# A two-layer attention and expert trunk: the heads of its first attention placed between weight units, with a rearranged router

## The diff under test

The first layer gets an order of its own. Its projection stages are loaded as queries, keys and values of heads 0 to 3, then those of heads 4 to 7 (`STAGES0`). A head's scores, transposes and output are issued between quarters of the units that follow; heads 0 to 3 stand between the projection units, heads 4 to 7 between the last projection units and the first two of W_O. The second stage of queries and of keys is computed in products 256 columns wide instead of pairs of 512 and 256. The two layers' bias vectors are written to DRAM separately. The router's first half of transposes moves into the last W_O unit, its count products are reordered, the filler products (`keep_busy`) become fewer and wider, and the gather reads `xn` in fp32 instead of the pair `xg_hi`, `xg_lo`.

```diff
+STAGES0 = (0, 2, 4, 1, 3, 5)
+STAGES1 = (0, 1, 2, 3, 4, 5)
...
+            def replicate(layer):
+                base, heads = BIAS[layer]
+                pool.wait_ge(biasv_ok, layer + 1)
+                dst = bass.AP(bias_dram[:].tensor, base, [[REL, P], [P * REL, heads], [1, REL]])
+                pool.dma_start(dst, relT[layer].unsqueeze(1).broadcast_to([P, heads, REL])).then_inc(bias_out[layer], 16)
...
+            pool.wait_ge(bias_out[0], 16)
+            load_strips(1, 0, 0, DA_HEADS // 2)
+            load_strips(2, 0, DA_HEADS // 2, DA_HEADS // 2)
+            replicate(1)
+            power(2, head_rstd[:, 0:DA_HEADS])
+            power(3, head_rstd[:, DA_HEADS:])
             pool.wait_ge(sc_ok, PAIRS)
-            load_strips(2, 1, 0, 8)
+            pool.wait_ge(bias_out[1], 16)
+            load_strips(3, 1, 0, 8)
...
 # scalar engine
+            def head_pT(j):
+                if j == 0:
+                    act.wait_ge(bias_out[0], 16)
+                act.wait_ge(pT_mm, j + 1)
+                if j >= 2:
+                    act.wait_ge(o_mm, j - 1)
+                act.activation(pT[:, j % 2, 0, :], ps[:, 6, 0:384], ACT.Copy).then_inc(pT_ok, 1)
+            def head_out(j):
+                act.wait_ge(o_mm, j + 1)
+                own = ps[:, 7, (j % 2) * SEQ:(j % 2 + 1) * SEQ]
+                act.activation(xn[:, :, j * P:(j + 1) * P], own.rearrange("p (t e) -> p t e", t=TT), ACT.Copy)
+                if j >= 1:
+                    act.wait_ge(o_ok, j)
+                for t in range(TT):
+                    last = act.activation(ff[:, t * P:(t + 1) * P], own[:, t * P:(t + 1) * P],
+                                          ACT.Square, accum_out=head_ss[:, 2 * j + t:2 * j + t + 1])
+                last.then_inc(o_ok, 1)
...
+            def first_layer(at, wo):
+                def gain(k):
+                    return gcol[:, 32:33]
+                hi(at + 2)
+                hi(at + 3)
+                hi(at + 4)
+                act.wait_ge(lam_dot, 1)
+                act.activation(lam[:, 2:4], lam[:, 0:2], ACT.Exp).then_inc(lam_exp, 1)
+                act.wait_ge(ld_rout, 16)
+                act.activation(rout_hi[:], rout[:], ACT.Copy).then_inc(rout_hi_ok, 1)
+                hi(at + 5)
+                hi(at + 6)
+                hi(at + 7)
+                exponents(0, 0)
+                v_chunk(0, at, 4, place=2)
+                hi(at + 8)
+                exponents(1, 1)
+                head_pT(0)
+                hi(at + 9)
+                exponents(2, 2)
+                head_out(0)
+                head_pT(1)
+                hi(at + 10)
+                exponents(3, 3)
+                head_out(1)
+                head_pT(2)
+                hi(at + 11)
+                head_out(2)
+                head_pT(3)
+                hi(wo)
+                head_out(3)
+                hi(wo + 1)
+                exponents(4, 4)
+                hT_high(1, gain, range(KT // 2))
+                act.wait_ge(bias_out[1], 16)
+                v_chunk(0, at, 5, place=5)
+                exponents(5, 5)
+                head_pT(4)
+                hi(wo + 2)
+                head_out(4)
+                exponents(6, 6)
+                head_pT(5)
+                head_out(5)
+                exponents(7, 7)
+                head_pT(6)
+                hi(wo + 3)
+                head_out(6)
+                head_pT(7)
+                head_out(7)
+                hT_high(1, gain, range(KT // 2, KT))
...
-                    last = act.activation(xg_hi[:, t, cols], xn[:, t, cols], ACT.Copy, scale=rstd[:, t:t + 1])
-                last.then_inc(xg_hi_ok, 1)
+                    last = act.activation(xn[:, t, cols], xn[:, t, cols], ACT.Copy, scale=rstd[:, t:t + 1])
+                last.then_inc(xg_ok, 1)
...
 # tensor engine
+                    if turn and k == 1:
+                        transpose_input(5, range(KT // 2))
...
+            def narrow_part(at, b, kh, m):
+                h, l = unit(at, 4)
+                o, cols = ps[:, b + m // 2, (m % 2) * SEQ:(m % 2 + 1) * SEQ], slice(m * P, (m + 1) * P)
+                for k in range(4):
+                    kk = 4 * kh + k
+                    mm = mm3(o, h[:, k, cols], l[:, k, cols], hT_hi[:, kk, :], hT_lo[:, kk, :],
+                             kk == 0 and m % 2 == 0, kk == KT - 1 and m % 2 == 1)
+                if m == 3:
+                    mm.then_inc(units_used, 1)
+            def rows_part(at, b, kh, k):
+                h, l = unit(at, 4)
+                kk = 4 * kh + k
+                for t in range(TT):
+                    mm = mm3(ps[:, b + t, :], tok(hT_hi, kk, t), tok(hT_lo, kk, t), h[:, k, :], l[:, k, :],
+                             kk == 0, kk == KT - 1)
+                if k == 3:
+                    mm.then_inc(units_used, 1)
+            def head_scores(j):
+                if j >= 1:
+                    pe.wait_ge(sc_ok, j)
+                for m in range(2):
+                    rows = slice(m * DH, (m + 1) * DH)
+                    pe.matmul(ps[:, 4 + m, 0:256], qk[rows, j, P:2 * P], qk[rows, 8 + j, :], start=True, stop=True)
+                    last = pe.matmul(ps[:, 4 + m, 256:384], qk[rows, j, 0:P], qk[rows, 8 + j, 0:P], start=True, stop=True)
+                last.then_inc(sc_mm, 1)
+            def head_transposes(j):
+                pe.wait_ge(pr_ok, j + 1)
+                if j >= 1:
+                    pe.wait_ge(pT_ok, j)
+                for i in range(3):
+                    last = pe.transpose(ps[:, 6, i * P:(i + 1) * P], s[:, j % 2, 0, i * P:(i + 1) * P], ident)
+                last.then_inc(pT_mm, 1)
+            def head_output(j):
+                pe.wait_ge(pT_ok, j + 1)
+                if j >= 2:
+                    pe.wait_ge(o_ok, j - 1)
+                cols, p = slice(j * P, (j + 1) * P), pT[:, j % 2, 0, :]
+                o0, o1 = (ps[:, 7, (j % 2) * SEQ + t * P:(j % 2) * SEQ + (t + 1) * P] for t in range(TT))
+                pe.matmul(o0, p[:, 256:384], v[:, 0, cols], start=True, stop=True)
+                pe.matmul(o1, p[:, 0:128], v[:, 0, cols], start=True, stop=False)
+                pe.matmul(o1, p[:, 128:256], v[:, 1, cols], start=False, stop=True).then_inc(o_mm, 1)
...
+            def first_layer(at, wo):
+                first_units()
+                inverse_roots(0)
+                pe.wait_ge(biasv_ok, 2)
+                pair_unit(at + 2, 4, 0, 0, rrow_last=True)
+                pair_unit(at + 3, 4, 0, 1)
+                pe.wait_ge(qk_ok, 1)
+                for k in range(4):
+                    rows_part(at + 4, 0, 0, k)
+                pe.wait_ge(qk_ok, 2)
+                head_scores(0)
+                for k in range(4):
+                    rows_part(at + 5, 0, 1, k)
+                head_scores(1)
+                for m in range(3):
+                    narrow_part(at + 6, 2, 0, m)
+                head_transposes(0)
+                narrow_part(at + 6, 2, 0, 3)
+                head_scores(2)
+                narrow_part(at + 7, 2, 1, 0)
+                pe.wait_ge(v_ok, 1)
+                head_output(0)
+                for m in range(1, 3):
+                    narrow_part(at + 7, 2, 1, m)
+                head_transposes(1)
+                narrow_part(at + 7, 2, 1, 3)
+                head_scores(3)
+                narrow_part(at + 8, 0, 0, 0)
+                head_output(1)
+                for m in range(1, 3):
+                    narrow_part(at + 8, 0, 0, m)
+                head_transposes(2)
+                narrow_part(at + 8, 0, 0, 3)
+                narrow_part(at + 9, 0, 1, 0)
+                head_output(2)
+                for m in range(1, 3):
+                    narrow_part(at + 9, 0, 1, m)
+                head_transposes(3)
+                narrow_part(at + 9, 0, 1, 3)
+                pe.wait_ge(qk_ok, 3)
+                rows_part(at + 10, 2, 0, 0)
+                head_output(3)
+                for k in range(1, 4):
+                    rows_part(at + 10, 2, 0, k)
+                pe.wait_ge(qk_ok, 4)
+                head_scores(4)
+                for k in range(3):
+                    rows_part(at + 11, 2, 1, k)
+                pe.wait_ge(xn_ok, 1)
+                transpose_input(1, range(KT // 2))
+                rows_part(at + 11, 2, 1, 3)
+                head_scores(5)
+                wait_hT(1, KT // 2 - 1)
+                rows_part(wo, 0, 0, 0)
+                head_transposes(4)
+                rows_part(wo, 0, 0, 1)
+                head_scores(6)
+                rows_part(wo, 0, 0, 2)
+                pe.wait_ge(v_ok, 2)
+                head_output(4)
+                rows_part(wo, 0, 0, 3)
+                head_transposes(5)
+                rows_part(wo + 1, 2, 0, 0)
+                head_scores(7)
+                rows_part(wo + 1, 2, 0, 1)
+                head_output(5)
+                rows_part(wo + 1, 2, 0, 2)
+                head_transposes(6)
```

(145 more changed lines are left out.)

338 lines of the change are left out of this document (128 added, 210 removed).

## The program it belongs to

```python
def diff_attention(h, w_qkv, w_o, lq1, lk1, lq2, lk2, subln_g, t5_table, layer_idx):
    q, k, v = jnp.split(h @ w_qkv, 3, axis=-1)
    q = q.reshape(B, S, DA_HEADS, 2, DA_HEAD_DIM)      # 8 heads, two maps of 64
    ...
        p = (_masked_softmax_map(qb[..., 0, :], kb[..., 0, :], bias, allowed, scale)
             - lam * _masked_softmax_map(qb[..., 1, :], kb[..., 1, :], bias, allowed, scale))
        outs.append(jnp.einsum('bhqk,bkhe->bqhe', p.astype(v.dtype), vb))
    o = jnp.concatenate(outs, axis=1)
    o = rmsnorm(o, subln_g, SUBLN_EPS) * (1.0 - lam_init)
    return o.reshape(B, S, D_MODEL) @ w_o
...
def moe_swiglu(h, router, w_gate_up, w_down):
    logits = (hf @ router).astype(jnp.float32)
    top_vals, top_idx = lax.top_k(logits, TOP_K)       # 2 of 8
    gates = jax.nn.softmax(top_vals, axis=-1)
    ...
    for e in range(N_EXPERTS):
        y = y + combine[:, e:e + 1] * swiglu(hf, w_gate_up[e], w_down[e])
...
def reference(...):
    for i in range(DEPTH):                             # DEPTH = 2
        h = rmsnorm(x, attn_norm[i])
        x = x + (diff_attention(h, ...) if i % 2 == 0 else chunk_attention(h, ...))
        h = rmsnorm(x, ffn_norm[i])
        x = x + (swiglu(h, ...) if i % 2 == 0 else moe_swiglu(h, ...))
    return rmsnorm(x, final_norm)
```

## Baseline

| what | value |
|---|---|
| time, median of 3 | 1439.93 us (1439.44 to 1440.95) |
| the profiled execution | time 1437.22 us, span 1435.2 us |
| TensorE matmul busy | 1396.0 us, 97% |
| VectorE, ScalarE busy | 1129.9 us, 940.5 us |
| mean granted clock of TensorE | 0.989 |
| read from HBM | 432.26 MB |

### Profiler output for the unedited kernel

The page is one execution under the profiler, slowest core; times in us unless marked ns, Lnnn a source line. Parts: engine busy times, 40 slices in busy tenths (PEclk is TensorE's granted clock), DMA queues, the critical chain, the costliest instruction groups (busy, mean ns, idle before and its releaser), DMA issues.

```text
span 1435.2 us, 18960 instructions
## 1 busy us (share of the span) xinstructions
PE 1396.0 (97%) x6622; PEld 1158.8 (81%) x6622; DVE 1129.9 (79%) x944; ACT 940.5 (66%) x868; POOL 61.3 (4%) x74
## 2 busy tenths in 40 slices
PE   9979999999989999999999999999999999999996
PEld 7858788878878788888888888888888888888885
DVE  6657544547557788888888888988888888888897
ACT  5366434344385577777777777777777777777774
POOL 2001000000012200000000000000000000001000
PEclk9989999999999899999999999999999999999999
DMA  9906677754524699999999999999999999999993
GB/s 353 381 6 205 230 238 246 265 178 171 178 87 149 239 396 394 385 396 375 372 386 386 374 379 394 370 372 395 376 371 384 390 362 393 394 361 388 396 395 123
DMA packets 200702, 453.32 MB, mean 316 GB/s; under 512 B 7553, under 2 KB 30274, under 8 KB 200658
## 3 DMA queue, kind: packets, MB, share of 16 engines
q1 hardware_dynamic: 193280, 426.27, 81.4%
q0 software_dynamic: 7168, 26.38, 4.8%
q10 hardware_dynamic: 210, 0.08, 0.0%
HBM read 432.26 MB, written 20.45 MB: 315 GB/s over the span
## 4 chain that ended last, share of the span: by engine, by line
PE 72%; issue 16%; DVE 2%; ACT 2%; POOL 1%; DMA 0%; POOLq 0%; DVEq 0%; ACTq 0%
PE ps L804 22%; PE ps L806 22%; PE ps L805 22%; PE ps L910 2%; PE ps L1128 1%; PE ps L911 1%; DVE w_lo L1290 1%; POOL qk L488 1%; DMA y_rows<-v 0%; PE ps L1092 0%; PE ps L1021 0%; ACT s L559 0%; PE ps L828 0%; PE ps L962 0%; ACT w_hi L506 0%
## 5 line engine op out<-in xcount | busy, mean ns | idle before, releaser
L1290 DVE TENSOR_TENSOR w_lo<-raw,w_hi 128x2048 fp32r<-128x2048 f32 x399 | 909.7, 2294 | 186.2 <-ACT w_hi L506 185.2
L506 ACT ACTIVATE w_hi<-raw 128x2048 fp32r<-128x2048 f32 x399 | 765.0, 1921 | 286.0 <-PE ps L806 229.5
L804 PE MATMUL ps<-w_hi,hT 128*128 128x512 f32 x1200 | 475.7, 396 | 3.8 <-DVE hT L1611 2.6
L806 PE MATMUL ps<-w_hi,hT 128*128 128x512 f32 x1200 | 468.8, 391 | 0.0
L805 PE MATMUL ps<-w_lo,hT 128*128 128x512 f32 x1200 | 467.8, 390 | 0.0
L804 PEld LDWEIGHTS ps<-w_hi,hT 128*128 128x128 f32 x1200 | 225.8, 188 | 50.1 <-DVE hT L1611 2.8
L806 PEld LDWEIGHTS ps<-w_hi,hT 128*128 128x128 f32 x1200 | 225.5, 188 | 48.3
L805 PEld LDWEIGHTS ps<-w_lo,hT 128*128 128x128 f32 x1200 | 226.0, 188 | 44.7
L804 PE MATMUL ps<-w_hi,aT_hi 128*128 128x512 f32 x528 | 205.8, 390 | 1.5 <-DVE aT_lo L1508 1.4
L806 PE MATMUL ps<-w_hi,aT_lo 128*128 128x512 f32 x528 | 205.5, 389 | 0.0
L805 PE MATMUL ps<-w_lo,aT_hi 128*128 128x512 f32 x528 | 205.4, 389 | 0.0
(11 more groups left out here) (201 smaller groups left out, 755.4 us busy)
## 6 DMA issues: line engine op xcount, KB each, us to landing
raw<-in_moe_w_gate_up SPq DMA_DIRECT2D x224, 1024.0 KB, 8.1
raw<-in_moe_w_down SPq DMA_DIRECT2D x112, 1024.0 KB, 7.4
raw<-in_dense_w_gate_up SPq DMA_DIRECT2D x22, 1024.0 KB, 6.3
raw<-in_chunk_w_qkv SPq DMA_DIRECT2D x12, 1024.0 KB, 5.1
raw<-in_diff_w_qkv SPq DMA_DIRECT2D x11, 1024.0 KB, 19.5
raw<-in_dense_w_down SPq DMA_DIRECT2D x11, 1024.0 KB, 4.9
y_rows<-qk POOLq DMA_DIRECT2D x9, 512.0 KB, 6.9
raw<-in_diff_w_o SPq DMA_DIRECT2D x4, 1024.0 KB, 15.2
```

The lines of the kernel that those rows point to most:

```text
L506: act.activation(w_hi[:, at.split, :], raw[:, at.raw, :], ACT.Copy).then_inc(hi_ready, 1)
L804: pe.matmul(o, hi_a, hi_b, start=start, stop=False)
L806: return pe.matmul(o, lo_a, hi_b, start=False, stop=stop)
L1290: dve.tensor_tensor(w_lo[:, at.split, :], raw[:, at.raw, :], w_hi[:, at.split, :].bitcast(F32), ALU.subtract).then_inc(lo_ready, 1)
```

## Timing with the edit

The edit hardly moved the run time (+0.42%).

| | before | changed |
|---|---|---|
| time, median | 1439.93 us (1436.43 to 1441.30, 11 runs) | 1445.46 us (1442.41 to 1448.36, 11 runs) |
| ratio to before | | 1.0042 (95% interval 1.0032 to 1.0051) |
| span of the profiled execution | 1435.2 us | 1442.8 us |
| mean granted clock | 0.989 | 0.989 |

What follows compares the result with a forecast made beforehand. The change was taken to act on two stretches where TensorE isn't fed, the first attention and the router, with savings moving the end one for one: 1439.9 - 3 - 4 = 1433 us, range 1424 to 1441.

Steps and rivals of the forecast that it cites:

- What the weave can win: First attention, 82 to 118 us: weaving heads between projection quarters wins at most the 17 us of gaps and clock.
- What is given back: First layer: bare tail 8 us, head 7's chain about 3, VectorE and ScalarE some 3; net for the weave -3 us.
- the bare tail: Behind head 7, TensorE has nothing left while squares, power, norm products, transposes and hi/lo split run; estimated 8 us.
- head 7's chain: Head 7's scores-to-transposes chain gets three quarters of a unit and lacks about 3 us.
- queues: VectorE and ScalarE, near 80% loaded in the weave, cost some 3 us more, with a clock falling in the tail.
- the narrow products cost what the pairs did: First layer's projection: narrow query and key units cost what the paired ones did, so no arithmetic is removed.
- The router: Second attention's transposes to gather's end, 16 us: earlier transposes, shorter VectorE path, 16 fp32 matmuls for 32; net -4 us.
- The way to the other side: Weave's in-order queues stall at every head, clock low, bare tail 8 us, slow fp32 gather: near 1445 us; slower 0.13.

## Looking back

### Why the prediction was wrong

The forecast was 1433 us, 3 us less from weaving the first attention into the weight units and 4 us less from the router; the time was 1445.46 us, ratio 1.0042 to before. The main cause is the order of the instructions on VectorE and ScalarE in the woven first layer. An instruction that TensorE needed soon stood behind one that was not due, in two places. In the changed kernel, the probabilities of heads 5 and 7 put ahead of the weight splits took 8.5 us off; lambda's exponential and the router's rounding put two weight units later took off 6.6; both together 15.8 (1429.8 us, ratio 0.9932), which turns the loss into a gain. These three figures compare ratios to the kernel before; in the traces the first layer alone became 6.7, 4.5 and 13.1 us shorter, and with both edits it is 3.5 us shorter than before the change, about the 3 us that had been forecast for the weave.

- **What the weave can win: 17 us, right.** In the kernel before, TensorE's stretch from the third projection unit to the end of W_O took 114.3 us, 11.5 of them waits for other engines and 6.8 lost to the clock, 18.3 in all. For the four early heads it was won whole: 50 to 100 us shows 50.00 us busy at a clock of 1.00.
- **What is given back: 14 us forecast, about 26 measured. This step failed.** The changed stretch takes 123.9 us. The forecast counted a bare tail (behind head 7 TensorE has nothing to do until the heads are normalised and transposed), head 7's chain from scores to transposes, and 3 us for loaded queues on VectorE and ScalarE. Measured were:
  - the bare tail, 8 us forecast: waits of 4.45 and 0.59 us and about 3.5 us of work lost to the clock from 125 to 140 us, 8.5 in all; right.
  - head 7's chain, 3 us forecast: 4.76 and 0.58 us. The main reason was not the short distance but the split of a weight unit ahead of its probabilities on VectorE, which idled 5.68 us for it and then worked 2.29 on it. With the probabilities put ahead this wait was 0.4 us and the next one, for the copy of the transposes, 1.1.
  - queues, 3 us forecast from load: 3.36 us at head 5 for the same order, 1.7 us at the low clock behind it and 1.38 us at head 5's scores (this one stayed with the order put right), 6.4 in all. Load, counted at near 80%, was the wrong measure: VectorE was busy for 30.95 of 50 us where nothing waited, and for 5.82 of 10 from 100 to 110 us, where TensorE was idle almost half the time.
  - lambda and the router's rounding, not in the forecast at all: the diff moved them ahead in both queues and put their loads behind a 1.5 MB write. ScalarE stood still for 10.17 us; TensorE waited 4.13 us and lost 1.7 more to the clock.
- **That the narrow products cost what the pairs did: nearly.** A quarter of a narrow unit took 1.47 us, so a unit 5.9 us against 5.6, about 1 us for four units.
- **The router, 4 us forecast: the size was near, most of the reasons were not.** With the old first layer and the new router the kernel took 1433.93 us, ratio 0.9952 (0.9935 to 0.9969), 6.9 us by the ratio, 4.4 by the medians, and 3.8 in the traces. The forecast named transposes that go ahead, less work for VectorE on the way to the gather, 16 fp32 products in place of 32, and a clock that may hold. The way to the gather got 1.1 us longer (28.5 to 29.6 us), and the 16 products stand in the trace as 32 records, 0.12 us apart against 0.11. What was won stands behind the gather's start, where the clock was low before: from 462 to 476 us it was 0.63, in the changed kernel around its gather 1.00. The gather's time fell from 6.0 us (its end was read as 467.2, it was 468.50) to 3.7 us. The kernel before had 3.8 us of work lost to the clock there. So by the traces the clock made most of the gain; whether the wider filler products hold it, or the one added behind the gather, no run separates. That the sum came near 4 us is in part luck.
- **The way to the other side was named and had the time, 1445; the number is in part luck too.** It said that the in-order queues would stall each other at every head. They did so at two heads and once for small loads, and no fp32 gather ran at the low clock, which that way also counted on. A chance of 0.13 was too small for it: the diff has both queues' orders written out side by side, and laying them beside each other would have shown a split waiting for a rounding that stands behind exponents.

The low clock was tested as the rival cause. Filled with products that nobody reads, the same waits cost 5.5 us less (1438.82 us, ratio 1.0004), with the clock at 1.0 throughout. That is about a third of the 15.8 us that the two orders explain, and the kernel before lost as much to the clock (6.8 us against 7.1).

The Trainium skill's "Perfetto Trace Analysis" (Tensor Engine Instruction) says that VectorE and ScalarE queues are strictly first in, first out, and the traces agree: neither the exponential for lambda nor the split was ever passed by a later instruction that was ready. What remains open: the traces give 9.6 us for the first layer and the medians 9.9, where the ratios of the new router alone and of the changed kernel say some 13; the new router alone has only four runs. The bare tail wasn't taken away by itself.

### What to carry to other kernels

When work is woven into another stream, write the queues of all engines side by side and ask of each instruction what it waits for and who waits behind it: put what the critical engine needs next ahead of what merely keeps a buffer ring turning. Shares of busy time don't show this, since an engine that stands in a queue wait looks free. Look also at the small, early things that a reordering drags along: 32 KB loads that are consumed two units sooner and issued behind a 1.5 MB write cost 6.6 us, about what the whole change was forecast to win; consumed two units later they kept TensorE waiting for nothing, though they landed no sooner.

### What was unexpected of the hardware

- Five 32 KB loads issued at 21 to 24 us behind a 1.5 MB write on the same software queue took 10.8 to 12.9 us to land, where the same loads issued ahead of it took 5.2 to 7.8. The DMA engines were busy all the time in both kernels. The Trainium skill's "Trainium Kernel Development and Optimization" (Key Constraints) says that DMAs from all issuing queues run on the same 16 DMA engines and interleave; the traces agree in that the small loads took long while the weights' loads from another queue ran. How much of the added 5 to 6 us is due to the write ahead of them no run separates.
- A filler of 512 columns in fp32 took about 0.9 us at the full clock, and four of them ahead of a wait of 4 to 5 us were enough to keep the clock at 1.0 behind it; each group ended before its wait did, by 0.46 to 1.33 us.
- About 20 us of the changed kernel's first layer were at half clock. Counting only TensorE's busy time in them, 7.1 us were lost, and filling the gaps won 5.5, since part of the slow time was idle anyway. The Trainium skill's "TensorE: Matmul & The Clock Gate" (Terms) prices throttled time at about the time multiplied by one minus the ratio; the estimate by it is 10 us, and the measurement decides.
